# Two layers of experts on one core: the second weight block of each layer is requested after the first expert's rows are turned

**Profiler page.** How to read it: one execution, slowest core, us unless ns; L and a number is a source line. 1 busy time by engine, 2 the same in 40 slices (tenths; PEclk the granted TensorE clock), 3 DMA queues, 4 the chain that set the end, 5 groups by cost and what they waited for, 6 DMA issues and landing times.

```text
span 1843.7 us, 27871 instructions
## 1 busy us (share of the span) xinstructions
PE 1722.3 (93%) x11207; PEld 1435.8 (78%) x11212; DVE 1149.3 (62%) x1527; ACT 1003.3 (54%) x1314; POOL 71.6 (4%) x68
## 2 busy tenths in 40 slices
PE   6999989899999979999999699999979989999898
PEld 3786665698888748889869488888849978887588
DVE  5341664798989665333345698989855784534554
ACT  4323653488888644224343488888834562443452
POOL 0000000100000010000000000000010000100100
PEclk9999999899999979999999799999989999999999
DMA  8546004899999863223454499999944433353511
GB/s 332 193 122 228 1 15 196 326 400 406 408 404 407 333 282 120 101 100 137 182 215 186 160 364 408 406 407 405 378 171 180 180 144 139 86 212 137 146 61 69
DMA packets 53125, 421.76 MB, mean 229 GB/s; under 512 B 17044, under 2 KB 18196, under 8 KB 30624
## 3 DMA queue, kind: packets, MB, share of 16 engines
q1 hardware_dynamic: 26416, 364.55, 50.3%
q0 software_dynamic: 8592, 32.69, 5.6%
q10 hardware_dynamic: 18016, 23.07, 3.6%
HBM read 399.27 MB, written 21.02 MB: 228 GB/s over the span
## 4 chain that ended last, share of the span: by engine, by line
PE 82%; DVE 8%; ACT 4%; DMA 4%; issue 2%; POOL 1%; SPq 0%; ACTq 0%; DVEq 0%; POOLq 0%
PE ps L732 47%; PE ps L867 18%; PE ps L689 3%; DMA ring<-w_all 2%; PE ps L712 2%; PE ps L878 1%; PE ps L739 1%; DMA arena<-y_d,tok_row 1%; PE ps L723 1%; PE ps L1301 1%; PE ps L885 1%; PE ps L1103 1%; PE ps L1374 1%; PE ps L1132 1%; PE ps L1107 1%
## 5 line engine op out<-in xcount | busy, mean ns | idle before, releaser
L2211 DVE TENSOR_TENSOR w_lo<-ring,w_hi 128x1024 fp32r<-128x1024 f32 x384 | 452.5, 1219 | 55.4 <-ACT w_hi L1592 53.3
L1592 ACT ACTIVATE w_hi<-ring 128x1024 fp32r<-128x1024 f32 x384 | 396.3, 1057 | 97.3 <-PE ps L867 55.9
L732 PE MATMUL ps<-XT_lo,arena_r 128*128 128x256 f32 (+1 forms) x1712 | 386.5, 300 | 10.1 <-DVE ring_r L2081 7.2
L732 PEld LDWEIGHTS ps<-XT_lo,arena_r 128*128 128x128 f32 x1712 | 283.9, 190 | 25.9 <-issue 7.9
L867 PE MATMUL ps<-w_hi,x_hi 128*128 128x256 f32 (+1 forms) x768 | 248.5, 324 | 2.7 <-issue 2.6
L867 PE MATMUL ps<-w_lo,x_hi 128*128 128x256 f32 (+1 forms) x768 | 244.7, 319 | 0.0
L867 PE MATMUL ps<-w_hi,x_lo 128*128 128x256 f32 (+1 forms) x768 | 244.6, 319 | 0.0
L732 PE MATMUL ps<-arena_r 128*128 128x512 f32 (+1 forms) x656 | 233.1, 363 | 10.8 <-DVE XT_lo L2377 4.0
L2081 DVE TENSOR_TENSOR ring_r<-ring,arena_r 128x1024 fp32r<-128x1024 f32 x96 | 113.6, 1221 | 120.9 <-ACT arena_r L1494 120.8
L732 PE MATMUL ps<-XT_lo,ring_r 128*128 128x256 f32 x640 | 182.1, 285 | 0.0
L867 PEld LDWEIGHTS ps<-w_hi,x_hi 128*128 128x128 f32 x768 | 145.9, 190 | 19.4 <-DVE w_lo L2211 4.3
(11 more groups left out here) (350 smaller groups left out, 2690.3 us busy)
## 6 DMA issues: line engine op xcount, KB each, us to landing
ring<-w_all SPq DMA_DIRECT2D x172, 2048.0 KB, 9.5
y_d<-arena ACTq DMA_DIRECT2D x32, 512.0 KB, 10.0
arena<-toep_d POOLq DMA_DIRECT2D x16, 384.0 KB, 9.8
arena<-rpb ACTq DMA_DIRECT2D x16, 192.0 KB, 3.8
xtok_d<-arena ACTq DMA_DIRECT2D x6, 512.0 KB, 2.6
hT<-h SPq DMA_DIRECT2D x2, 1024.0 KB, 6.3
arena<-cb_d POOLq DMA_DIRECT2D x1, 1536.0 KB, 8.5
arena<-cc_d POOLq DMA_DIRECT2D x1, 959.0 KB, 5.6
```

The costliest lines, as they stand in the source:

```text
L732: last = nc.tensor.matmul(out, a, b, start=(first and i == 0), stop=(final and i == 2))
L1592: nc.scalar.activation(w_hi[:, q], slot(b, "p (q c) -> p q c", q=4)[:, q], ACT.Copy).then_inc(hi_rdy, 1)
L2211: nc.vector.tensor_tensor(w_lo[:, q], slot(base + n, "p (q c) -> p q c", q=4)[:, q], as_f32(w_hi[:, q]), ALU.subtract).then_inc(*split_sig ...
```

**Old kernel.**

| | before |
|---|---|
| median of three executions | 1845.63 us |
| the profiled execution, its own time | 1845.46 us |
| span in the profile | 1843.7 us |
| TensorE busy | 1722.3 us (93%) |
| TensorE weight load busy | 1435.8 us (78%) |
| VectorE busy | 1149.3 us (62%) |
| ScalarE busy | 1003.3 us (54%) |
| GpSimd busy | 71.6 us (4%) |
| mean granted TensorE clock | 0.969 |
| chain that ended last | PE 82%, DVE 8%, ACT 4%, DMA 4% |

**Reference program.**

```
gate = ...                       # per token: two experts of the 16, with weights
out = zeros_like(tok)
for e in range(16):
    hid = silu(tok @ w1[e]) * (tok @ w3[e])      # 1024 -> 512
    out = out + gate[:, e:e+1] * (hid @ w2[e])   # 512 -> 1024
```

**Modification.**

```diff
-            holds = {B_MOE0 + 1: (x_st, 64), B_ADA3 + 2: (y_st[0][1], 128), B_RET: (f_cmb, 3), B_IB + 1: (y_st[1][1], 128), B_Z1: (f_cmb, 6)}
+            holds = {B_MOE0 + 1: (f_x, 1), B_MOE1 + 1: (f_x, EXPERTS + 1), B_ADA3 + 2: (y_st[0][1], 128), B_RET: (f_cmb, 3), B_IB + 1: (y_st[1][1], 128), B_Z1: (f_cmb, 6)}
```

**After the run.** Run time stayed within half a per cent, up by 0.5%.

The changed kernel takes 1856.28 us (median of 6; 1851.55 to 1857.72) against 1845.84 us for the kernel before in the same comparison (median of 6; 1841.79 to 1847.58). The ratio is 1.005, 95% interval 1.0036 to 1.0063, which is 6.6 to 11.6 us slower. Forecast were 1853.8 us, 8.35 us more, in a range of 1849.8 to 1860.3. The profiled execution took 1852.42 us, with a span of 1850.6 us (6.9 more than before).

What follows compares the result with a forecast made beforehand. TensorE, without idle time in the steady part, and the chain of waits at each layer's start were taken as the bound. 3.15 + 3.1 (w3) + 0.4 (w2) + 1.7 (clock) - 0 (gather) gave 1853.8 us, range 1849.8 to 1860.3.

Steps and rivals of the forecast that it cites:

- The gather's gain: Layer 0's first gather may land some 4 us earlier; gain between 0 and 0.32 us, taken as 0.
- w3 late: First expert's w3 lands 8.2 us after its request, delaying ACT's fourth quarter 3.15 us in layer 0, 3.1 in layer 1.
- w2 late: First expert's w2, queued behind w3, may miss ACT's want: 0.2 us per layer, ends 0 and 1.0.
- The clock: After TensorE's new idle time the granted clock may halve: one fall in the two layers, 1.7 us, ends 0 and 3.4.
- The sum: Whole kernel: late w3, late w2 and clock, less the gather's gain, make 8.35 us more, 1853.8 us.
- A: Weight stream stays behind in each layer, 2 to 4 us per layer above the sum, say 1860 us; chance 0.09.
- B: w3's request is early enough: block lands in 6.8 us, clock holds, 3.5 us lost, 1849.0 us; chance 0.05.
- C: Layer 0, 333 to 345 us: gather was the real limit, layer begins 4.0 us earlier, 1841.5 us; chance 0.03.

Runs made afterwards that it cites:

- early rows: Kernel before, layer 0 without eight warming matmuls, DVE making x_lo after w_lo's first quarter: 0.9993; with layer 0's w3 also held until the first gather landed: 0.9997.
- changed, again: The changed kernel run once more with nothing altered, beside the other kernels on one chip: 1854.28 us, 1.0054 of the kernel before.
- third gather late: The changed kernel, with the third expert's gather going out only when the first expert's w3 has landed: 1853.56 us, 1.0040 of the kernel before.
- with filling: The changed kernel plus 14 unread bf16 matmuls on TensorE between the first expert's w1 and w3 products, each layer: 1856.86 us, 1.0056 of the kernel before.

**Why the prediction was right, point by point.**

**The gather's gain, taken as 0.** Right. The gather landed in 5.9 us instead of 10.0 and the transposes start 5.09 us after the list matmuls either way. Before, that was argued from two rows. The early rows show that the cover was just these two things: with both taken away TensorE's first product comes 14.09 us after the gather's request while the gather is slow, and 11.45 when it is fast.

**w3 late, 3.15 and 3.1 us.** The mechanism is right in both layers, and layer 1's size too. Measured where the prediction measured it, at ACT's fourth quarter, layer 1's is at 1062.84 + 3.90 x 3/4 = 1065.8, 3.1 us later in the layer than before. Layer 0's is at 354.58 + 2.93 = 357.5, 4.7 us later, above that term's high end of 4.3: this term was mis-sized. What failed in it is the transfer time of 8.2 us. It was 9.8, above the stated end of 9.4, and the two runs closest to it gave 9.3 and 9.2. The row of the same layer had said 9.4, and I had averaged it away with a median over the whole kernel and with layer 1's row. Accordingly ACT's first copy of w3 started 5.4 us later than 349.16 and not about 4, and TensorE was idle for 4.1 us, where 3.7 was the late end. Fifteen of the sixteen increments were there 8.2 us after the request, and a block counts as landed with the sixteenth. The reason given for 8.2, that the third gather now starts after w3, was worth about 0.4 us only.

**w2 late, 0.2 us per layer.** It landed before it was wanted, by 0.2 us in layer 0 (360.10 against 360.30) and by 0.05 in layer 1 (1068.49 against 1068.54), so the term is 0. w2 landed 5.5 and 5.7 us behind w3, where 5.8 was taken from the earlier trace rows.

**The clock, one fall at 1.7 us.** Two falls in the first profile, one in the second, one each where one layer waits. They followed idle times of 2.6 to 4.1 us, and after 2.75 us (changed, again) and 1.95 us (third gather late), both in layer 1, there was none, so the length of the idle time alone doesn't tell. The price was wrong: against the 7.94 us from w3 to w2 without a fall, one cost 8.80 - 7.94 = 0.86 us in layer 0 and 8.59 - 7.94 = 0.65 in layer 1, not 1.7. Without a fall TensorE waits for the copies during its products with w3 (with filling it is busy 3.45 of 4.00 us), so half the clock doesn't cost half the stretch. Two errors offset each other: twice as many falls at half the price, 1.5 us against 1.7.

**The sum.** The distances cost 5.46 + 3.65 = 9.1 us. Of these the falls are 0.86 + 0.65 = 1.5, and the late w3 is the rest, 4.6 + 3.0 = 7.6. Forecast were 6.25 for w3, 0.4 for w2 and 1.7 for the clock, 8.35 in all. That the sum came so near is in part luck: w3 was put 1.35 us too low, w2 and the clock together 0.6 too high, and the number of falls changes from one execution to the next. The ratios give 9 to 10 us.

**Rivals.** A, the stream stays behind: refuted by 270.59 and 270.64 us for the fifteen other experts and by the kernel that holds w2. B, early enough: held for the turned rows, no w3 landed in under 7.8 us. C, the gather as the limit: refuted as a gain of this change, though the 4 us exist; they are worth something only without the warm-up batch and with DVE's order changed, and then the late w3 takes them.

**What to carry to other kernels.**

A prefetch may be put off without cost until its landing meets the first engine that wants it, and not a microsecond longer: compare request plus landing time, read from a row of the same stage with the same transfers beside it, with the time of the first reader. Take the slowest such row rather than a median, since the reader waits for the last of a load's increments. Here w2 had 1.3 us to spare and cost nothing; w3 had none and cost 4.6 and 3.0 us, and the falls of the clock came on top. What is freed for another transfer counts only if that transfer's reader was waiting; a wait of 0.3 us in the profile is all that there is to win, until its cover is taken away too.

**What the runs showed of the hardware that I had not expected.**

The same 2 MB transfer took 9.1 to 9.8 us at layer 0's start and 7.8 to 8.8 at layer 1's in every kernel that asked for it at the turned rows, with or without a gather beside it; the last of 16 increments was 1.6 us behind the others in the changed kernel's layer 0, and 0.5 to 1.6 us behind in all eleven layer starts in which a 16 KB instruction packet ran beside the load. With an indirect gather of 0.5 MB in flight whose request was 3 us old, a 2 MB load took 9.5, 10.7 and 10.8 us in three cases, while a gather asked for just after the load added about 0.5. One 3.4 us stretch at half the clock cost 0.65 to 0.9 us.
